# The last stage of a mixture-of-experts layer: gates moved into the experts' results, and gathers that add in the DMA in place of TensorE products

## Chip, cores and metric

One core of a Trainium2 chip runs the whole layer as one program. The metric is device time in microseconds (us) of that core. Three runs of the kernel before took 1682.93, 1690.5 and 1692.47 us; the median, 1690.5 us, is the time before.

## What is computed

The reference is a backbone layer: modulation, a mixer of gated DeltaNet and differential attention heads, a LayerNorm, and a hierarchical mixture of experts (the best of 4 groups, then 2 of the 8 experts in it) with a second LayerNorm. All is f32. What matters here is the end, for 1024 tokens of 1024 features:

```python
# gate: (tokens, 2), the two softmax weights of a token's experts
y[t]  = gate[t, 0] * expert[e0](h[t]) + gate[t, 1] * expert[e1](h[t])
x     = layer_norm(alpha * x + g2 * y, ln2_g, ln2_b)       # alpha = 2 ** 0.25
```

`layer_norm` subtracts the mean and divides by sqrt(variance + eps). Scaling its whole input by 1/alpha gives the same output if eps is divided by alpha squared.

## The kernel before

The program is a list of phases with a barrier of all engines between them; in each phase every engine has its own list of instructions, written out by hand, and semaphores tie them together. An engine works through its list in order, so a wait holds up all that stands behind it. Two phases are touched, `routed_experts` (which is `routing` and `experts` in one block) and `combine`.

**routing** (from line 2371) sorts the 2048 picks (8 tiles of 128 tokens, two picks each) by expert, in blocks of 32 rows; four blocks make a quad of 128 rows. VectorE computes for each pick the quad (`part_of`), the place in it (`in_part`) and, as 0/1 tables, `is_part` (128 x 16 picks x 24 quads) and `row_hot` (128 x 16 picks x 128 places). TensorE multiplies `row_hot` with `part_hot` (line 2581, 16 products in fp32r), which gives the token of each place in each quad, `tok`. VectorE then computes the gates (2546 to 2550) and copies `ranks` (2552), which releases `routed`. SP asks for the weights of the first two experts when `planned` comes (2344, 2348: gate, up and down, 2 MB each), and GpSimd gathers the first two quads of x by `tok` (2436).

**experts** (from 2609): SP waits for `routed` and asks for the third expert's weights and then one expert after the other, each time waiting until the buffer that it fills has been copied out. TensorE turns a gathered quad of x (2745), multiplies it with the hidden weights (2753) and, after SiLU on ScalarE (2813) and the product on VectorE (2879), with the down weights (2765). VectorE copies the hidden weights from the landing buffer (2863, and 2903 for the first expert), ScalarE the down weights (2820, 2846). `keep_y` (line 2875) multiplies the down result by `rep_g`, the modulation gate g2, and ScalarE's queue stores each quad in the scratch tensor `yb` in HBM (2838). There is room for 24 quads, and those not used are filled with zeros by SP (2722). When the last weights are copied, SP loads the residual rows `x1` (8 tiles, 4 MB) and the LayerNorm rows `late_ln` and counts them on `early`.

**combine** (from 2916): per tile of 128 tokens GpSimd gathers the two picked rows of `yb` into `y1` and `y2` (2957, 16 gathers of 128 rows of 4 KB), all issued in a row. VectorE writes the diagonals `by_alpha` and `by_gate` (2987, 2988), and TensorE forms alpha * x1 + gate0 * y1 + gate1 * y2 in PSUM as products with them (2970, 2980, 2981; four tiles are held at a time). VectorE takes the statistics (2995, 2997), centres and multiplies by ln2_g (3001); ScalarE takes the root (3021). Tiles 0, 1 and 7 are finished by VectorE (3010), tiles 2 to 6 (`BY_POOL`) are scaled by ScalarE (3026) and get ln2_b added by GpSimd (2961), which comes behind all gathers in its list. SP stores the tiles in order (2949).

Of the kernel before, what the change touches and what calls it, by code (L numbers as in the profile page):

```python
# [42 lines left out]
COUNT = 96  # L43
SMALL = COUNT + P
# [2323 lines left out]
def routing(m, block):  # L2368
# [12 lines left out]
    m.keep["raw_loaded"] = {n: [m.sem(f"w_{n}_loaded{u}", lasting=True) for u in range(k)] for n, k in (("hidden", SLOTS), ("down", 2))}  # L2381
    rep_g = m.keep["rep_g"] = m.sb("rep_g", [P, D // SUBS])
# [28 lines left out]
    is_part = m.sb("r_is_part", [P, PICKS, QUADS])  # L2411
    dve_did, act_did, rounded, counted, chosen, keyed, sorted_, placed_, based = (
# [27 lines left out]
    def _(dve):  # L2440
# [106 lines left out]
        link(ts(v["den"][:, :], v["e2"][:, :], 1.0, None, ALU.add))  # L2547
# [4 lines left out]
        cp(ranks[0:1, :], m.psum[0:1, 5 * NC:5 * NC + RANKS]).then_inc(routed, 1)  # L2552

# [10 lines left out]
    @block.tensor  # L2564
    def _(pe):
        ones, before = sums_of[:, 0, :], sums_of[:, 1, :]
        every = choice.M[:, :, :].rearrange("p t e -> p (t e)")
        pe.wait_ge(rounded, 1)
        pe.wait_ge(chosen, 1)
        nc.tensor.matmul(m.bank(1, TL * NE), ones, every, start=True, stop=True).then_inc(counted, 1)  # L2570
        nc.tensor.matmul(m.bank(0, TL * NE), before, every, start=True, stop=True)
        pe.wait_ge(keyed, 1)
        nc.tensor.matmul(m.bank(3, NE), ones[0:NE, :], before_key[0:NE, :], start=True, stop=True).then_inc(sorted_, 1)
        pe.wait_ge(placed_, 1)
        nc.tensor.matmul(m.bank(4, NE), ones[0:NE, :], before_pos[0:NE, :], start=True, stop=True).then_inc(based, 1)
        pe.wait_ge(ordered, 1)
        nc.tensor.matmul(m.psum[0:1, 6 * NC:6 * NC + P], lists[:, 0:1], m.keep["ident"], start=True, stop=True).then_inc(order_turned, 1)
        for n in range(PICKS):
            if n % TL == 0:
                pe.wait_ge(picked, n // TL + 1)  # L2580
            last = nc.tensor.matmul(m.bank(2, QUADS), row_hot[:, n, :], part_hot[:, n, :], start=(n == 0), stop=(n == PICKS - 1))
        last.then_inc(token_summed, 1)
        pe.wait_ge(listed, 1)
        nc.tensor.matmul(m.psum[0:1, 5 * NC:5 * NC + P], lists[:, 1:2], m.keep["ident"], start=True, stop=True).then_inc(turned, 1)
    m.top = top
# [14 lines left out]
def experts(m, block):  # L2600
# [19 lines left out]
    xm = [m.sb(f"i_xm{u}", [P, KD, P]) for u in U2]  # L2620
    rep_g, run_mod, mod_ready = m.keep["rep_g"], m.keep["run_mod"], m.sem("i_mod_ready")
# [75 lines left out]
    def _(sp):  # L2697
        sp.wait_ge(routed, 1)
        experts_ = sp.value_load(plan[0:1, PLAN_EXPERTS:PLAN_EXPERTS + 1], min_val=2, max_val=NE)
# [155 lines left out]
    def _(dve):  # L2855
# [15 lines left out]
        def keep_y(b, i, u, s):  # L2871
            dve.wait_ge(used["down"], b * KE + KE)
            if s == 0:
                dve.wait_ge(stored[u], 16 * SUBS * i)
            nc.vector.tensor_tensor(yo[u][:, s, :], down_bank(s), rep_g[:, :], ALU.mult).then_inc(y_kept, 1)
# [31 lines left out]
        ahead = [after, look(2)]  # L2907
        mix(0, 0)
        blocks(dve, block=body)
# [6 lines left out]
def combine(m):  # L2916
    nc, d, gate, row, ident = m.nc, m.dram, m.keep["gate"], m.keep["row"], m.keep["ident"]
    x1, rep_ln, early = m.keep["x1"], m.keep["late_ln"], m.keep["early"]
    m.top, m.limit = m.after_rows, COLD
    y1, y2, acc = ([m.sb(f"j_{n}{t}", [P, D]) for t in range(TL)] for n in ("y1", "y2", "acc"))  # L2920
    m.top, m.limit = COLD + 4 * D * (TL + 2), 229312
    by_gate, by_alpha = m.sb("j_by_gate", [P, 2, TL, P]), m.sb("j_by_alpha", [P, P])
# [3 lines left out]
    diagonal, summed, std, own = (m.sem("j_" + n) for n in ("diagonal", "summed", "std", "dve_link"))  # L2926
    stats, centred, inverted, scaled, dve_ready, pool_ready = (m.sem("j_" + n) for n in ("stats", "centred", "inverted", "scaled", "dve_ready", "pool_ready"))
    out = d["out"].rearrange("(t p) n -> t p n", p=P)
    HELD = 4
# [4 lines left out]

    def sums(t):
        return m.psum[:, 2 * (t % HELD) * NC:2 * (t % HELD) * NC + D]

    with nc.Block() as block:  # L2938
# [25 lines left out]
        def _(pe):  # L2964
            halves = [slice(c * NC, (c + 1) * NC) for c in range(2)]
            pe.wait_ge(diagonal, 1)
            pe.wait_ge(early, 16 * (TL + 1))
            def residual(t):
                for here in halves:
                    nc.tensor.matmul(sums(t)[:, here], by_alpha[:, :], x1[t][:, here], start=True, stop=False)  # L2970

            for t in range(HELD):
                residual(t)
            for t in range(TL):
                if t >= HELD:
                    pe.wait_ge(centred, t - HELD + 1)
                    residual(t)
                pe.wait_ge(gathered[t], 32)
                for here in halves:
                    nc.tensor.matmul(sums(t)[:, here], by_gate[:, 0, t, :], y1[t][:, here], start=False, stop=False)  # L2980
                    nc.tensor.matmul(sums(t)[:, here], by_gate[:, 1, t, :], y2[t][:, here], start=False, stop=True).then_inc(summed, 1)  # L2981

        @block.vector
        def _(dve):
            link = Link(dve, own)
            tt, stt = nc.vector.tensor_tensor, nc.vector.scalar_tensor_tensor
            nc.vector.tensor_scalar(by_alpha[:, :], ident, ALPHA, None, ALU.mult)  # L2987
            tt(by_gate[:, :, :, :].rearrange("p j t n -> p (j t) n"), ident.unsqueeze(1).to_broadcast([P, 2 * TL, P]),  # L2988
               gate[:, :, :].rearrange("p j t -> p (j t)").unsqueeze(2).to_broadcast([P, 2 * TL, P]), ALU.mult).then_inc(diagonal, 1)
# [58 lines left out]
def constants():  # L3048
# [19 lines left out]
    small[:, 69] = NORM_EPS  # L3068
    ids = (np.arange(P)[:, None] + P * np.arange(TL)[None, :]).astype(np.float32)
# [48 lines left out]
```

## Time and profile before

| | us |
|---|---|
| time before, median of three runs | 1690.5 |
| the profiled execution, its own time | 1683.64 |
| span of its trace | 1681.9 |
| TensorE busy (89% of the span) | 1495.7 |
| VectorE busy (55%) | 927.6 |
| ScalarE busy (41%) | 694.2 |
| GpSimd busy (12%) | 209.9 |

The profile is of one execution; its times count from the start of the span. PE is TensorE's products, PEld its weight loads, DVE VectorE, ACT ScalarE, POOL GpSimd, SP the engine that mostly issues DMAs; a "q" behind a name is the engine's queue of instructions. "L2957" is a line of the kernel before. In a row of instructions in order of time the first two numbers are start and length, and the bracket at the end is the idle time before and what ended it. A product of f32 shows as two records. "issue" means that the engine waited for nothing that the profile shows. The granted clock is a share of TensorE's 2.4 GHz: 1.00, or 0.50 for 1.2 GHz.

Routing ends near 1156 us, the experts run from there to 1618, the last rows of `yb` are stored by about 1625, and the last stage starts behind its barrier at 1628.

### The profile page before, as it was taken

How to read it: one execution, taken by the hardware profiler on the slowest of the kernel's cores; microseconds unless marked ns; L12 is line 12 of the kernel's file. 1: busy time of each engine (PE TensorE's matmuls, PEld its weight loads, DVE VectorE, ACT ScalarE, POOL GpSimd, SP SyncE). 2: the span in 40 equal slices, each digit the busy share in tenths (PEclk: the TensorE clock that was granted, in tenths of full speed). 3: DMA queues.
4: the chain of work that ended last, by engine and by line, in shares of the span. 5: the costliest groups of instructions: out<-in, count | busy, mean ns of one | idle time of the engine just before them, and what ended most of it. 6: DMA issues, size and time to landing. Idle time of an engine off the chain costs nothing. (4 is left out here: it accounts for less than half of the span.)

```text
span 1681.9 us, 46845 instructions
## 1 busy us (share of the span) xinstructions
PE 1495.7 (89%) x19436; PEld 1102.2 (66%) x19436; DVE 927.6 (55%) x1855; ACT 694.2 (41%) x1585; POOL 209.9 (12%) x274
## 2 busy tenths in 40 slices
PE   5799998999977899986999989964999999998768
PEld 3578886779967788874666668852656565665433
DVE  6798762332115556558989957865151553444416
ACT  5444431012235455534767745532141433533311
POOL 0000001000034445324000000000000000000024
PEclk8899999999987999997999989985999999999989
DMA  9312324542133345213011024417849789999976
GB/s 369 114 63 95 100 79 161 201 157 76 50 108 116 109 116 142 85 54 122 20 44 51 7 92 176 163 67 287 350 166 379 268 333 418 414 420 418 370 259 242
DMA packets 115265, 305.31 MB, mean 182 GB/s; under 512 B 11010, under 2 KB 57682, under 8 KB 106074
## 3 DMA queue, kind: packets, MB, share of 16 engines
q1 hardware_dynamic: 93178, 244.95, 38.7%
q0 software_dynamic: 10336, 46.67, 7.8%
q10 hardware_dynamic: 11520, 10.49, 2.0%
q8 instruction: 160, 2.62, 0.6%
q14 instruction: 71, 0.58, 0.1%
HBM read 256.41 MB, written 45.67 MB: 180 GB/s over the span
## 5 line engine op out<-in xcount | busy, mean ns | idle before, releaser
L2753 PE MATMUL psum<-now_hidden,i_xm 128*32 128x256 f32 x4992 | 291.9, 387 | 13.0 <-DVE now_hidden L2863 12.2
L2753 PEld LDWEIGHTS psum<-now_hidden,i_xm 128*32 128x32 f32 x4992 | 162.1, 112 | 125.5 <-DVE now_hidden L2863 16.1
L2765 PE MATMUL psum<-now_down,i_hT 128*32 128x256 f32 x2464 | 147.1, 379 | 3.1 <-ACT now_down L2820 3.0
L2879 DVE TENSOR_TENSOR i_h<-i_silu,psum 128x128 f32<-128x128 f32 x78 | 22.2, 285 | 203.0 <-ACT i_silu L2813 203.0
L2863 DVE COPY now_hidden<-raw_hidden 128x1024 f32 x168 | 104.2, 691 | 27.1 <-DMA raw_hidden<-in_w_up 18.9
L2765 PEld LDWEIGHTS psum<-now_down,i_hT 128*32 128x32 f32 x2464 | 79.7, 110 | 57.2 <-ACT now_down L2820 5.0
L2803 ACT ACTIVATE i_xm<-psum,run_mod 128x128 f32<-128x128 f32 x163 | 63.2, 455 | 121.8 <-issue 81.8
L124 PE MATMUL psum<-hT_head,wm_head 128*128 128x512 f32 (+1 forms) x256 | 96.9, 378 | 11.2 <-DVE hT_rest L415 6.9
L1918 PE MATMUL psum<-dkT,f_qT 64*128 64x512 f32 (+1 forms) x384 | 89.7, 575 | 17.4 <-ACT f_E L1968 14.9
L1968 ACT ACTIVATE f_E<-psum,f_mx 128x1280 f32<-128x1280 f32 (+2 forms) x96 | 92.9, 972 | 18.6 <-DVE f_mx L2029 17.7
L124 PE MATMUL psum<-hT_head,wm_rest 128*128 128x512 f32 (+1 forms) x256 | 95.4, 373 | 0.0
L124 PE MATMUL psum<-hT_rest,wm_head 128*128 128x512 f32 (+1 forms) x256 | 95.1, 371 | 0.0
L2813 ACT ACTIVATE i_silu<-psum 128x128 f32<-128x128 f32 x78 | 21.7, 278 | 176.1 <-PE psum L2753 176.1
L1940 PE MATMUL psum<-dv,f_AT 128*128 128x128 f32 x640 | 85.0, 281 | 4.7 <-DVE f_o L2049 4.7
L2820 ACT ACTIVATE now_down<-raw_down 128x1024 f32 x84 | 81.9, 1048 | 10.6 <-DMA raw_down<-in_w_down 6.1
L1940 PEld LDWEIGHTS psum<-dv,f_AT 128*128 128x128 f32 x640 | 78.9, 197 | 6.4 <-DVE f_o L2049 6.4
L124 PE MATMUL psum<-wt_rest,hT_head 128*128 128x512 f32 x208 | 81.7, 393 | 0.0
L1974 ACT ACTIVATE f_AT<-psum 128x512 f32<-128x512 f32 (+1 forms) x96 | 50.5, 527 | 66.4 <-PE psum L1930 66.4
L1499 ACT ACTIVATE e_pc<-psum 128x128 f32<-128x128 f32 x100 | 26.5, 285 | 123.6 <-PE psum L1359 122.7
L662 DVE SCALAR_TENSOR_TENSOR conv<-padded,cw,conv 128x1282 f32<-128x1282 f32 x48 | 74.6, 1555 | 1.7
L2732 POOL DMA_INDIRECT i_x<-xn,tok x20 | 18.9, 945 | 408.6 <-PE psum L2745 408.6
L2028 DVE TENSOR_REDUCE f_mx<-psum 128x1 f32<-128x768 f32 x64 | 60.8, 951 | 13.0 <-PE psum L1918 13.0
(378 smaller groups left out, 3027.6 us busy)
## 6 DMA issues: line engine op xcount, KB each, us to landing
raw_hidden<-in_w_gate SPq DMA_DIRECT2D x22, 2048.0 KB, 24.9
raw_hidden<-in_w_up SPq DMA_DIRECT2D x22, 2048.0 KB, 30.4
raw_down<-in_w_down SPq DMA_DIRECT2D x22, 2048.0 KB, 21.1
wa_late<-in_w_ada POOLq DMA_DIRECT2D x16, 1024.0 KB, 5.6
yb<-i_y ACTq DMA_DIRECT2D x80, 128.0 KB, 10.0
wa<-in_w_ada SPq DMA_DIRECT2D x8, 1024.0 KB, 13.6
wt<-in_w_in SPq DMA_DIRECT2D x4, 2048.0 KB, 9.1
wm<-in_w_in SPq DMA_DIRECT2D x12, 512.0 KB, 4.0
```

The lines of the kernel that those rows point to most:

```text
L124: last = nc.tensor.matmul(out, a, b, start=(first and n == 0), stop=(final and n == 2))
L662: ins = nc.vector.scalar_tensor_tensor(y, padded[u][:, j:j + wide], cw[:, c * CONV + j:c * CONV + j + 1], y, ALU.mult, ALU.add)
L1918: last = nc.tensor.matmul(scores(c, key, key + w), qT[t % 2][rows, h, :], dkT[rows, h, key:key + w], start=True, stop=True)
L1940: last = nc.tensor.matmul(m.bank(7, P, h * P), AT[n % 2][:, t, :], dv[:, t, h * P:(h + 1) * P], start=(t == 0), stop=(t == TT - 1))
L1968: nc.scalar.activation(E[n % 2][c][:, a:z], scores(c, a, z), ACT.Exp, bias=mx[n % 2][c][:, 2:3], scale=SC, accum_out=rs[n % 2][c][:, part: ...
L1974: nc.scalar.activation(AT[n % 2][:, t0:t0 + w, :].rearrange("p t n -> p (t n)"), m.bank(6, w * P), ACT.Copy).then_inc(kept[g], 1)
L2028: link(nc.vector.tensor_reduce(x[:, 1:2], scores(c, NC, TOK), AX, ALU.max))
L2753: last = nc.tensor.matmul(by_blocks(hidden_bank(s)[j * SUB:(j + 1) * SUB, :]), xm[u][:, k, s * SUB:(s + 1) * SUB], columns_of(now["hidden" ...
L2765: last = nc.tensor.matmul(down_bank(s)[j * SUB:(j + 1) * SUB, :], hT[s % 2][:, k * SUB:(k + 1) * SUB], now["down"][:, k, j * WIDE:(j + 1) ...
L2803: last = nc.scalar.activation(xm[u][:, k, :], m.bank(k // 4)[:, k % 4 * P:(k % 4 + 1) * P], ACT.Identity, scale=run_mod[:, 1, k:k + 1], bi ...
L2820: nc.scalar.activation(now["down"][:, k, :], down_slot(place, k), ACT.Copy).then_inc(copied["down"], 1)
L2863: nc.vector.tensor_copy(now["hidden"][:, :, k, :], loaded[:, :, k, :]).then_inc(copied["hidden"], 1)
```

## The change

In routing, TensorE also computes the gate of each place in each quad (16 products of `row_hot` with `part_gate`, now in f32, then 16 products with pieces of the identity that bring it to one column per block), and VectorE keeps it as `gate_col`. The gates are divided by alpha: `den` is multiplied by alpha. `keep_y` multiplies by that column beside `rep_g`. In the last stage the residual tile itself, `x1`, becomes `acc`: the two gathers of a tile add to it in the DMA. The second gather of a tile waits until the first has landed; `LEAD` = 3 sets how many first gathers go ahead. TensorE has nothing left in this stage. The eps of this LayerNorm is divided by alpha squared (`late_eps`). SP waits for `gate_turned` before it asks for the third expert's weights.

```diff
 routing
-        link(ts(v["den"][:, :], v["e2"][:, :], 1.0, None, ALU.add))
+        link(ts(v["den"][:, :], v["e2"][:, :], 1.0, ALPHA, ALU.add, ALU.mult))
...
         cp(ranks[0:1, :], m.psum[0:1, 5 * NC:5 * NC + RANKS]).then_inc(routed, 1)
+        flat_gate = gate[:, :, :].rearrange("p j t -> p (j t)")
+        tt(part_gate[:, :, :], is_part[:, :, :], each_pick(flat_gate, QUADS), ALU.mult).then_inc(gated, 1)
+        dve.wait_ge(gate_summed, 1)
+        cp(gate_quads[:, :], m.bank(7, QUADS)).then_inc(gate_kept, 1)
...
+        pe.wait_ge(gated, 1)
+        for n in range(PICKS):
+            last = nc.tensor.matmul(m.bank(7, QUADS), row_hot[:, n, :].bitcast(F32), part_gate[:, n, :], start=(n == 0), stop=(n == PICKS - 1))
+        last.then_inc(gate_summed, 1)
+        pe.wait_ge(gate_kept, 1)
+        for s in range(SUBS):
+            for j in range(SUBS):
+                last = nc.tensor.matmul(m.bank(7, QUADS, P + s * QUADS)[j * SUB:(j + 1) * SUB, :], m.keep["ident"][:, s * SUB:(s + 1) * SUB],
+                                        gate_quads[:, :], start=True, stop=True, tile_position=(0, j * SUB))
+        last.then_inc(gate_turned, 1)
 experts
         sp.wait_ge(routed, 1)
+        sp.wait_ge(gate_turned, 1)
...
-            nc.vector.tensor_tensor(yo[u][:, s, :], down_bank(s), rep_g[:, :], ALU.mult).then_inc(y_kept, 1)
+            nc.vector.scalar_tensor_tensor(yo[u][:, s, :], down_bank(s), gate_col[:, b:b + 1], rep_g[:, :], ALU.mult, ALU.mult).then_inc(y_kept, 1)
...
+        dve.wait_ge(gate_turned, 1)
+        nc.vector.tensor_copy(gate_col[:, :].rearrange("p (q s) -> p s q", s=SUBS),
+                              m.bank(7, BLOCKS, P).rearrange("p (s q) -> p s q", s=SUBS)).then_inc(gate_ready, 1)
         mix(0, 0)
+        dve.wait_ge(gate_ready, 1)
         blocks(dve, block=body)
 combine
-            for t in range(TL):
-                for j, y in enumerate((y1, y2)):
-                    pool.indirect_dma_start(out=y[t][:, :], out_offset=None, in_=d["yb"],
-                                            in_offset=bass.IndirectOffsetOnAxis(ap=row[:, j, t:t + 1], axis=0)).then_inc(gathered[t], 16)
+            def add_pick(t, j):
+
+                if j:
+                    pool.wait_ge(gathered[t], 16)
+                pool.indirect_dma_start(out=acc[t][:, :], out_offset=None, in_=d["yb"],
+                                        in_offset=bass.IndirectOffsetOnAxis(ap=row[:, j, t:t + 1], axis=0),
+                                        compute_op=ALU.add).then_inc(gathered[t], 16)
+
+            pool.wait_ge(early, 16 * (TL + 1))
+            for t in range(TL + LEAD - 1):
+                if t < TL:
+                    add_pick(t, 0)
+                if t >= LEAD - 1:
+                    add_pick(t - LEAD + 1, 1)
             for t in BY_POOL:
                 pool.wait_ge(scaled, BY_POOL.index(t) + 1)
                 nc.gpsimd.tensor_tensor(acc[t][:, :], acc[t][:, :], rep_ln[:, 1, :], ALU.add).then_inc(pool_ready, 1)
-        @block.tensor
...
-            nc.vector.tensor_scalar(by_alpha[:, :], ident, ALPHA, None, ALU.mult)
...
             def measure(t):
+                dve.wait_ge(gathered[t], 32)
                 for c in range(2):
-                    dve.wait_ge(summed, 2 * t + c + 1)
-                    last = nc.vector.bn_stats(st[:, c, :], sums(t)[:, c * NC:(c + 1) * NC])
+                    last = nc.vector.bn_stats(st[:, c, :], acc[t][:, c * NC:(c + 1) * NC])
...
-                stt(acc[t][:, :], sums(t), mv[t][:, 0:1], rep_ln[:, 0, :], ALU.subtract, ALU.mult).then_inc(centred, 1)
+                stt(acc[t][:, :], acc[t][:, :], mv[t][:, 0:1], rep_ln[:, 0, :], ALU.subtract, ALU.mult).then_inc(centred, 1)
...
-                nc.scalar.activation(sd[t][:, :], mv[t][:, 1:2], ACT.Sqrt, bias=m.keep["eps_ln"]).then_inc(std, 1)
+                nc.scalar.activation(sd[t][:, :], mv[t][:, 1:2], ACT.Sqrt, bias=late_eps).then_inc(std, 1)
```

## Rows read from the trace of the kernel before

**Rows 1.** the chain that ended last, last stage: start us, length us, engine, tile and line
```profile
1628.35 2.21 DVE j_by_gate L2988
...
1630.60 9.43 PE psum L2970 x16
...
1673.51 0.87 PE psum L2981 x2
...
1674.41 0.71 DVE j_st L2995
...
1677.90 0.66 DVEq L2938
```

**Rows 2.** stretches of the last stage: busy us of each engine, clock, DMA share, GB/s
```profile
1628.00:1632.00 4.00, 1.40 (x2) 0.83 (x3) 2.43 (x2) 1.28 (x1) 2.95 (x2) 0.50 0.00 0
1632.00:1656.00 24.00, 24.00 (x53) 10.45 (x52) 12.83 (x21) 2.33 (x5) 14.79 (x16) 0.93 0.99 374
1656.00:1675.00 19.00, 18.37 (x43) 7.79 (x41) 11.16 (x19) 5.47 (x7) 10.97 (x5) 1.00 0.34 135
...
1650.00:1652.00 2.00, 2.00 (x6) 0.87 (x5) 1.97 (x4) 0.00 (x0) 0.48 (x1) 1.00 1.05 426
```

**Rows 3.** DMA queue and issues, 1600 to 1685: size and us to landing
```profile
q0 software_dynamic: 2304, 8.39, 26.2%
...
out<-j_acc SPq DMA_DIRECT2D x7, 512.0 KB, 4.6
...
out<-j_acc SPq DMA_DIRECT2D x2, 256.0 KB, 2.0
j_y<-yb,row POOLq DMA_INDIRECT x16, 6.6
```

**Rows 4.** instructions in order of time, GpSimd: first and last of the 16 gathers
```profile
1628.75 2.62 POOL L2957 DMA_INDIRECT j_y<-yb,row  x1 [43.27 <-POOLq L3040]
...
1649.54 0.94 POOL L2957 DMA_INDIRECT j_y<-yb,row  x1 [0.30 <-issue]
```

**Rows 5.** groups of instructions in the last stage
```profile
L2961 POOL TENSOR_TENSOR j_acc<-j_acc,j_rep_ln 128x1024 f32<-128x1024 f32 x5 | 11.7, 2345 | 13.0 <-ACT j_acc L3026 13.0
...
L3001 DVE SCALAR_TENSOR_TENSOR j_acc<-psum,j_mv,j_rep_ln 128x1024 f32<-128x1024 f32 x8 | 10.3, 1284 | 0.3
```

**Rows 6.** instructions in order of time, VectorE, the same stretch
```profile
1149.20 0.56 DVE L2518 TENSOR_TENSOR r_is_part<-r_part_of,small 128x384 f32<-128x384 f32 x1
...
1156.35 0.25 DVE L2552 CAST ranks<-psum 1x100 int32<-1x100 f32 x1 [0.26 <-DVE gate L2550]
...
1159.44 4.91 DVE L2903 COPY now_hidden<-raw_hidden 128x1024 f32<-128x1024 f32 x8 [2.63 <-DMA raw_hidden<-in_w_up]
```

**Rows 7.** instructions in order of time, TensorE, from routing to the first experts
```profile
1151.34 3.59 PE L2581 MATMUL psum<-r_part_hot,r_row_hot 128*128 128x24 f32 x16 [6.70 <-DVE r_row_hot L2523]
...
1163.52 1.95 PE L2745 MATMUL psum<-mask,i_x 128*128 128x128 f32 x8 [8.08 <-issue]
1166.17 6.04 PE L2753 MATMUL psum<-now_hidden,i_xm 128*32 128x256 f32 x64 [0.70 <-ACT i_xm L2803]
...
1173.23 3.66 PE L2753 MATMUL psum<-now_hidden,i_xm 128*32 128x256 f32 x64
```

**Rows 8.** instructions in order of time, ScalarE, the same stretch
```profile
1165.57 2.91 ACT L2803 ACTIVATE i_xm<-psum,run_mod 128x128 f32<-128x128 f32 x8 [26.18 <-PE psum L2745]
...
1173.57 0.28 ACT L2813 ACTIVATE i_silu<-psum 128x128 f32<-128x128 f32 x1
```

**Rows 9.** stretches of the experts' stage, columns as in rows 2
```profile
1163.00:1170.00 7.00, 5.78 (x44) 3.37 (x48) 1.34 (x3) 4.43 (x10) 0.95 (x1) 0.50 1.04 428
1180.00:1240.00 60.00, 60.00 (x1076) 36.51 (x1072) 16.01 (x42) 10.12 (x29) 2.47 (x3) 1.00 0.61 239
...
1500.00:1600.00 100.00, 86.92 (x1452) 50.52 (x1448) 43.07 (x92) 37.12 (x69) 3.78 (x4) 0.95 0.97 396
```

**Rows 10.** one line (2875) in the experts' stage: shortest, median, longest ns
```profile
L2875 DVE TENSOR_TENSOR i_y<-psum,rep_g x77: 384/424/426, 1178.7 to 1617.7; 128x256 f32<-128x256 f32 x77
```

More of the change, by code:

```diff
@@ L43 @@
 COUNT = 96
+LATE_EPS = 71
 SMALL = COUNT + P
@@ L2381, in routing @@
     m.keep["raw_loaded"] = {n: [m.sem(f"w_{n}_loaded{u}", lasting=True) for u in range(k)] for n, k in (("hidden", SLOTS), ("down", 2))}
+    gate_turned = m.keep["gate_turned"] = m.sem("r_gate_turned")
     rep_g = m.keep["rep_g"] = m.sb("rep_g", [P, D // SUBS])
@@ L2411, in routing @@
     is_part = m.sb("r_is_part", [P, PICKS, QUADS])
+    part_gate = m.sb("r_part_gate", [P, PICKS, QUADS])
+    gate_quads = m.sb("r_gate_quads", [P, QUADS])
+    gated, gate_summed, gate_kept = (m.sem("r_" + n) for n in ("gated", "gate_summed", "gate_kept"))
     dve_did, act_did, rounded, counted, chosen, keyed, sorted_, placed_, based = (
@@ L2620, in experts @@
     xm = [m.sb(f"i_xm{u}", [P, KD, P]) for u in U2]
+    gate_col, gate_turned, gate_ready = m.sb("i_gate_col", [P, BLOCKS]), m.keep["gate_turned"], m.sem("i_gate_ready")
     rep_g, run_mod, mod_ready = m.keep["rep_g"], m.keep["run_mod"], m.sem("i_mod_ready")
@@ L2916, in combine @@
 def combine(m):
-    nc, d, gate, row, ident = m.nc, m.dram, m.keep["gate"], m.keep["row"], m.keep["ident"]
-    x1, rep_ln, early = m.keep["x1"], m.keep["late_ln"], m.keep["early"]
+    nc, d, row = m.nc, m.dram, m.keep["row"]
+    acc, rep_ln, early = m.keep["x1"], m.keep["late_ln"], m.keep["early"]
+    late_eps = m.keep["small"][:, LATE_EPS:LATE_EPS + 1]
     m.top, m.limit = m.after_rows, COLD
-    y1, y2, acc = ([m.sb(f"j_{n}{t}", [P, D]) for t in range(TL)] for n in ("y1", "y2", "acc"))
-    m.top, m.limit = COLD + 4 * D * (TL + 2), 229312
-    by_gate, by_alpha = m.sb("j_by_gate", [P, 2, TL, P]), m.sb("j_by_alpha", [P, P])
     st = m.sb("j_st", [P, 2, 6])
@@ L2925, in combine @@
     gathered, stored = ([m.sem(f"j_{n}{t}") for t in range(TL)] for n in ("gathered", "stored"))
-    diagonal, summed, std, own = (m.sem("j_" + n) for n in ("diagonal", "summed", "std", "dve_link"))
+    std, own = m.sem("j_std"), m.sem("j_dve_link")
     stats, centred, inverted, scaled, dve_ready, pool_ready = (m.sem("j_" + n) for n in ("stats", "centred", "inverted", "scaled", "dve_ready", "pool_ready"))
     out = d["out"].rearrange("(t p) n -> t p n", p=P)
-    HELD = 4
+    LEAD = 3
     BY_POOL = (2, 3, 4, 5, 6)
@@ L2933, in pieces @@
         return [slice(0, D)] if t < TL - 1 else [slice(0, NC), slice(NC, D)]
-    def sums(t):
-        return m.psum[:, 2 * (t % HELD) * NC:2 * (t % HELD) * NC + D]
     with nc.Block() as block:
@@ L2961, in _ @@
                 nc.gpsimd.tensor_tensor(acc[t][:, :], acc[t][:, :], rep_ln[:, 1, :], ALU.add).then_inc(pool_ready, 1)
-        @block.tensor
[L2964 to L2981, printed above, removed]
         @block.vector
@@ L2985, in _ @@
             link = Link(dve, own)
-            tt, stt = nc.vector.tensor_tensor, nc.vector.scalar_tensor_tensor
-            nc.vector.tensor_scalar(by_alpha[:, :], ident, ALPHA, None, ALU.mult)
-            tt(by_gate[:, :, :, :].rearrange("p j t n -> p (j t) n"), ident.unsqueeze(1).to_broadcast([P, 2 * TL, P]),
-               gate[:, :, :].rearrange("p j t -> p (j t)").unsqueeze(2).to_broadcast([P, 2 * TL, P]), ALU.mult).then_inc(diagonal, 1)
+            stt = nc.vector.scalar_tensor_tensor
             dve.wait_ge(early, 16 * (TL + 1))
             def measure(t):
+                dve.wait_ge(gathered[t], 32)
                 for c in range(2):
-                    dve.wait_ge(summed, 2 * t + c + 1)
-                    last = nc.vector.bn_stats(st[:, c, :], sums(t)[:, c * NC:(c + 1) * NC])
+                    last = nc.vector.bn_stats(st[:, c, :], acc[t][:, c * NC:(c + 1) * NC])
                 link(last)
@@ L3068, in constants @@
     small[:, 69] = NORM_EPS
+    small[:, LATE_EPS] = LN_EPS / ALPHA ** 2
     ids = (np.arange(P)[:, None] + P * np.arange(TL)[None, :]).astype(np.float32)
```

## Prediction

> **What bounds the kernel now.** I read the chain that ended last, then the stretches of the last stage with engine and DMA shares, then the groups of instructions there, the DMA issues, and at last the stretch between routing and the first expert, because the change adds work to it.
>
> The chain of the last stage is TensorE's [rows 1]. It starts when the gate diagonals are written (1630.60) and runs without a gap to 1674.38: 43.8 us of products that weight and add two gathered tiles and the residual, 0.86 us for each pair of records once the clock is at its upper level. The first eight products (16 records, since an f32 product shows as two) took 9.43 us, 0.59 per record against 0.43 later. Behind it come the last tile's statistics and shaping and a store, 1674.41 to the span's end at 1681.9: 7.5 us.
>
> The DMA bound lies close beside it. From 1632 to 1656 the DMA is busy 0.99 of the time at 374 GB/s [rows 2]: 9.0 MB in 24 us, of which the 16 gathers are 8.39 MB [rows 3]. One plain gather of 524 KB therefore costs 1.40 us of DMA time. GpSimd issues them at one per 1.25 us, from 1628.75 to 1649.54 with a first one of 2.62 [rows 4]. After 1656 the DMA falls to a share of 0.34 and TensorE alone sets the pace [rows 2]. So if TensorE goes, some 18 us are open (1656 to 1674), less what the next engine needs.
>
> **The change part by part.**
>
> *Removed from the last stage:* 48 products and the two diagonal writes (2.5 us before the first product). All 43.8 us of the chain go, and what comes next decides.
>
> *VectorE* keeps its work. Per tile: two bn_stats of 0.71 [rows 1], an aggregate, the centring of 1.28 [rows 5] and a reciprocal, some 2.85 us, and 1.3 more for the tiles that it shapes. Eight tiles make some 26 us. Its operands move from PSUM to SBUF; I cost that at nothing, as it isn't the bound in any case below.
>
> *GpSimd* gets an order with waits: A is a tile's first pick, B its second; A0 A1 A2 B0 A3 B1 ... A7 B5 B6 B7. Each B waits for its own A to land. Queued behind the last B on the same engine are the five additions of 2.35 us [rows 5], whose tiles' stores SP issues in order. So the end is: A7 landed + 1.25 (issue of B7) + 5 x 2.35 + 4.6 for the store of tile 6 + some 1.3 until the span ends (the last VectorE write ended at 1678.56, a 256 KB store lands in 2.0 [rows 3], the span ended at 1681.9) = A7 + 18.9 us, unless tile 7 itself is later. In the kernel before these additions ran while TensorE was still at work; that cover is gone.
>
> *An adding gather.* The trace has none. From below: nothing more than the plain 1.40 us. From above: three times it, 4.2 us, if reading the source, reading the destination and writing follow each other. I take 2.8 us: the shares show the 16 DMA engines full with one stream read and one written [rows 2]; an add must also read the destination tile, and another 524 KB read costs what the first costs, while the writing stays beside it.
> Sum: 16 x 2.8 = 44.8, and two stores (tiles 0 and 1, the only ones not behind GpSimd's queue) of 1.4 each: the last byte is there at 1632.0 + 47.6 = 1679.6. A7 is the fourth from the end, 8.4 us earlier, and lands some 1.6 us after its data (half of what a 4.6 us store has beyond 1.4 us of data): 1672.8. Plus 18.9: 1691.7. Tile 7 lands at 1681.2 and needs 7.5 + 0.7 (both halves' statistics now come after the landing): 1689.4, earlier. So the stage ends 9.8 us later than before.
>
> The Trainium skill, page Collectives: The Full Stack, section Part 3: Why 7× under link rate, speaks against this change too: a reduce in the DMA takes two source reads on one ring, and so ran at half of a copy's rate (62.28 against 32.35 GB/s). No row of this trace shows an adding transfer; by its ratio of 1.93 a gather would take an estimated 2.7 us and the whole change +10 us; by the plain row, 1.40 us, it would be -7.0, the first rival below.
>
> *Routing and the first expert.* After the copy of the ranks (1156.35 + 0.25) VectorE forms gate times is_part, the shape of the 0.56 us row [rows 6]: 1157.2. TensorE would be idle until 1163.52 [rows 7]; into this gap go 16 products with 128 weight columns. As fp32r the same 16 took 3.59 us; in f32 each is two records: 7.2 us, to 1164.4. VectorE, now waiting for that sum, stands ahead of its own copies of the first weights (they ran from 1159.44 for 4.91 us); after 0.4 us for the kept sum they run 1165.3 to 1170.2. Then 16 products with 32 weight columns, 32 records at 0.094 (the 6.04 us row of 64): 3.0 us, so the first turning of x begins at 1167.8 instead of 1163.52: +4.3. ScalarE's string from there to the first SiLU (1165.57 to 1173.57 [rows 8]) shifts along. On the other side, TensorE is now busy from 1157.2. Before, it worked at a granted clock of 0.50 from 1163 to 1170 (1.2 of 2.4 GHz) [rows 9], and the first expert block took 6.04 us where the second took 3.66 [rows 7]. If the clock rises earlier by the new work, the second set of products, the turning and the first block get back up to 5 us, which ends at -0.7. I take +1.5, near the middle: both ends hang on when the clock rises, and no row of this stretch settles that.
> SP's new wait delays the third expert's loads to some 1168. That costs nothing: the first two experts' loads (six of 2 MB, 12.6 MB, asked for from 1147 on) keep the DMA full until about 1177 at the 428 GB/s of this stretch, its share 1.04 [rows 9]. The shift itself goes through to the end: TensorE is full from 1180 to 1240, and from 1500 to 1600, where it is 87% busy and the DMA 0.97, loads wait for buffers that TensorE freed [rows 9].
>
> *The gate in the experts' results:* a scalar_tensor_tensor in place of a tensor_tensor of 0.424 us, x77 [rows 10]. The one form took 1.28 us for 1024 columns [rows 5], the other 2.21 for 2048 [rows 1], so 256 columns differ by 0.04 us at most; VectorE is idle three quarters of 1180 to 1240 [rows 9], TensorE asks for it two blocks later: nothing. If that cover went, 77 x 0.04 = 3.1 us.
>
> **Sum:** +9.8 + 1.5 = +11.3 us, for the profiled execution 1683.64 to 1694.9. That execution lies 6.9 us under the median shown (1690.5); on the median, 1701.8 us.
>
> **The rivals.**
> *The add is free* (not slower). The gathers keep 1.40 us. Place: the DMA engines' read side; it decides where a gather costs under about 1.9 us. GpSimd then sets the pace: A7 is the 13th issue, 1628.75 + 2.62 + 0.30 + 11 x 1.25 = 1645.4, and B0 waits some 2.5 us for A0 to land, so 1647.9; landing 6.6 us later [rows 3], 1654.5; plus 18.9: 1673.4, or -8.5, and -7.0 with the routing. For it: the engines have some room over the mean pace, 426 GB/s between 1650 and 1652 [rows 2]. Against: the DMA share is already 0.99 at 374. The gain would be less than the 18 us that are open, because GpSimd's additions now follow its gathers.
> *Something between*, 2.1 us: the last byte at 1668.4, A7 at 1663.7, end 1682.6: +0.7, with the routing +2.2, no difference. For it: the destination is read in SBUF, not in HBM, so the second read may be the cheaper one. Against: the full shares don't tell the two apart.
> *Dearer than two streams*, 4.2 us: last byte 1702, tile 7 lands at 1703.6, end 1711.8: +29.9, +31.4 with the routing. For it: nothing in the trace overlaps a read and a write of one tile. Against: the wait of B for A leaves four gathers in flight, so one gather's latency is covered.
> That TensorE's work doesn't really vanish is true in part: 32 products of it stand in routing, counted above.
>
> **How the numbers follow.** The forecast 0.46, free 0.24, between 0.14, dearer 0.16. A measurement of this kernel can tell about 0.5% (8.4 us) from no change. Of the forecast some 0.29 lies above that and 0.17 below, since a routing cost of -0.7 or a gather of 2.5 us brings it under; of the free case about half lies beyond -8.4 (front at its lower end), 0.13, and 0.11 within. Faster 0.13, same 0.17 + 0.14 + 0.11 = 0.42, slower 0.29 + 0.16 = 0.45. The range reaches from the free case with the lower front (-9.2, 1681.3, rounded to 1682) to the forecast with a gather of 3.2 us and the upper front (+20 or so, 1711); outside lies most of the dearer case. The forecast's own range is 1695 to 1711.
>
> **What would show each step.** Right: DMA share near 1.0 from 1632 to about 1680 in the last stage with half of the bytes per us; gathers spaced about 2.8 us; the chain through GpSimd's waits for gathered tiles and its additions. Wrong: the DMA share falling well under 0.9 while gathers are open (latency, not streams), GpSimd issuing every 1.25 us (the add is free), or the first SiLU over 5 us later than 1173.57 (the front is mis-sized).

## The result and the profile after

The changed kernel took 1704.99 us (median of 6 runs, 1699.43 to 1712.31), the kernel before, run beside it, 1687.93 us (6 runs, 1682.93 to 1692.47). The ratio is 1.010, with an interval of 1.008 to 1.012: slower by 17.1 us, where the forecast was 11.3. The profiled execution took 1712.31 us (span 1710.4).

The end of the chain that ended last has no product of TensorE any more:

```profile
1661.46 13.53 DMA j_x<-yb,row
1674.98 0.26 issue
1675.24 13.51 DMA j_x<-yb,row
1688.75 0.02 issue
1688.77 1.30 DVE j_st L3002 x2
...
1690.34 5.79 DVE j_x L3008
...
1697.66 3.22 DVE j_x L3008
...
1702.42 3.22 DVE j_x L3008
...
1706.50 0.66 DVEq L2958
```

Two things are to be seen. Gathers (`j_x` is the residual tile, now the sum) stand where the products stood [rows 1], and one of them is 13.5 us on its way. Behind them comes VectorE's centring, L3008, an instruction of 1.28 us before [rows 5], at 5.79, 3.22 and 3.22 us. The second was not in the forecast.

The stretches of the last stage, with the columns of [rows 2]:

```profile
1645.00:1648.00 3.00, 0.00 (x0) 0.00 (x0) 0.00 (x0) 1.28 (x1) 1.94 (x2) 0.50 0.00 0
1648.00:1660.00 12.00, 0.00 (x0) 0.00 (x0) 0.00 (x0) 0.00 (x0) 9.32 (x7) 0.50 1.04 187
1660.00:1690.00 30.00, 0.00 (x0) 0.00 (x0) 18.06 (x29) 4.92 (x8) 15.51 (x11) 0.50 1.06 226
1690.00:1710.40 20.40, 0.00 (x0) 0.00 (x0) 16.91 (x16) 3.18 (x5) 9.71 (x5) 0.50 0.49 175
```

With gathers alone on it the DMA is full (a share of 1.04) at 187 GB/s, half of the 374 of [rows 2]. The queue that gathers use says the same, from 1640 to 1712:

```profile
q0 software_dynamic: 2304, 8.39, 60.7%
...
j_x<-yb,row POOLq DMA_INDIRECT x16, 10.6
```

60.7% of 72 us, shared by 16 gathers, is 2.73 us of packet time each; [rows 3] give 26.2% of 85 us, or 1.39 us each, for the same bytes. The ratio is 1.96. The landing came 10.6 us after the issue, against 6.6.

The span is 28.5 us longer than that of before. 9.4 us of this lie ahead of all that the change touches: routing's first product (L2570 in before) began at 1145.86 in this execution and at 1136.47 in that of before, and over all profiled executions that followed it lay anywhere from 1136.8 to 1145.7. So I compare pieces, each from a start of its own: the front (that product to the first product with hidden weights) took 31.20 us against 29.70; the experts (from there to the issue of the last quad's first store to `yb`) 458.72 against 452.20; the tail (first gather to the end) 64.65 against 53.15. That is +1.5, +6.5 and +11.5; the short wait between experts and tail makes up the difference to 28.5.

### The profile page after: what moved, and what is told of

Read it like the earlier page. It is cut to its first block and busy times, and to the rows that moved or that the text cites. A ratio compares the mean times of both kernels' runs of the same rounds, so it can differ in the third digit from the quotient of the medians.

```text
span 1710.4 us, 46784 instructions
## 1 busy us (share of the span) xinstructions
PE 1466.1 (86%) x19404; PEld 1096.2 (64%) x19404; DVE 939.2 (55%) x1856; ACT 693.7 (41%) x1585; POOL 218.0 (13%) x274
## 5 line engine op out<-in xcount | busy, mean ns | idle before, releaser
L2774 PE MATMUL psum<-now_hidden,i_xm 128*32 128x256 f32 x4992 | 291.4, 386 | 13.1 <-DVE now_hidden L2884 11.5
L125 PE MATMUL psum<-hT_head,wm_head 128*128 128x512 f32 (+1 forms) x256 | 96.8, 378 | 11.3 <-DVE hT_rest L416 6.9
```

The lines of the kernel that those rows point to most:

```text
L125: last = nc.tensor.matmul(out, a, b, start=(first and n == 0), stop=(final and n == 2))
L2774: last = nc.tensor.matmul(by_blocks(hidden_bank(s)[j * SUB:(j + 1) * SUB, :]), xm[u][:, k, s * SUB:(s + 1) * SUB], columns_of(now["hidden" ...
```

## Experiments

Twelve kernels were profiled, two of them (before and changed) twice. This table has the pieces in us; "two waits" are TensorE's for copied down weights, about 95 and 230 us after the first hidden product.

```
kernel                     front   experts  two waits     tail
before                     29.70   452.20   0.82  0.89   53.15
before, again (e8)         29.71   451.69   0.71  1.11   53.36
changed                    31.20   458.72   2.63  2.33   64.65
changed, again (e4)        31.21   454.52   2.28  2.06   64.89
e1 ln2_g in PSUM           31.21   458.73   2.31  2.33   59.72
e2 plain gathers           31.21   455.98   2.43  2.19   46.34
e3 all shaped by VectorE   31.21   455.93   2.40  2.19   62.14
e5 gates only              31.18   457.52   2.16  2.11   52.23
e6 adds only               29.75   451.95   0.83  0.73   63.82
e7 two tiles by VectorE    29.72   456.50   0.77  0.91   46.64
e9 factor form only        30.06   452.80   1.01  1.18   52.56
e10 late loads only        29.83   451.67   1.03  0.89   53.01
e11 code shift, before     29.71   455.12   1.95  2.04   53.33
e12 code shift, changed    32.59   452.42   1.22  1.03   64.84
```

### The halves of the change: e5, e6, and both kernels again

e5 is the kernel before with the gates formed in routing and multiplied into `yb`, and its last stage with a plain identity in place of the gate diagonals. e6 is the changed kernel without any of routing's gates.

```diff
 e5, against before (and all of routing's and the experts' edits of the change)
-            nc.vector.tensor_scalar(by_alpha[:, :], ident, ALPHA, None, ALU.mult)
+            nc.vector.tensor_scalar(by_alpha[:, :], ident, 1.0, None, ALU.mult)
...
-               gate[:, :, :].rearrange("p j t -> p (j t)").unsqueeze(2).to_broadcast([P, 2 * TL, P]), ALU.mult).then_inc(diagonal, 1)
+               ident.unsqueeze(1).to_broadcast([P, 2 * TL, P]), ALU.mult).then_inc(diagonal, 1)
 e6, against the changed kernel (and without the gate products)
-        sp.wait_ge(gate_turned, 1)
...
-            nc.vector.scalar_tensor_tensor(yo[u][:, s, :], down_bank(s), gate_col[:, b:b + 1], rep_g[:, :], ALU.mult, ALU.mult).then_inc(y_kept, 1)
+            nc.vector.tensor_tensor(yo[u][:, s, :], down_bank(s), rep_g[:, :], ALU.mult).then_inc(y_kept, 1)
```

> One part of the change alone: gates multiplied into the experts' results, with the last stage of before (plain gathers, TensorE sums, now with identities instead of gates). By my sum this costs +1.5 us (-0.7 to +4.6), ratio 1.000 to 1.002. Rival (the gates in the experts' stage cost as much as the profile suggests, +8 us): ratio about 1.005.

> The other part alone: the last stage of the changed kernel on routing and experts of before; it leaves the gates out of the result. The last stage alone should carry +11.5 us (65.4 against 53.8): ratio 1.006 to 1.008. Rival (the gates' part carries half): the ratio is 1.005 or less.

> The kernel before unaltered, to have the stages of a second execution: if executions differ ahead of routing by themselves, its routing starts 2 us or more away from the first; the last stage is 53.8 us within 0.5.

> The changed kernel unaltered, for how far its stages differ between executions. If the 9.4 us that came before routing and the 6.5 us in the experts' stage are of one execution and not of the change, the start of routing lies 5 to 12 us earlier here and the experts' stage (first hidden product to last store) is 3 to 6 us shorter; the last stage is 65 us again. If they belong to the change, both are within 1 us of the first execution.

Gates only: 1691.07 us, ratio 1.0031 (1.0012 to 1.0050). Adds only: 1700.1 us, ratio 1.0077 (1.0057 to 1.0097). The two repeats, one run each, took 1686.57 and 1707.75 us. The gates alone came out between the two values expected (1.000 to 1.002, and 1.005), the adds alone where they were expected. The halves add up to the whole, and the table says where each lies: the adds in the tail (63.82), the gates in the front (31.18) and in two waits of the experts (2.16 and 2.11). The front's +1.5 us is in every kernel with gates, to 0.03 us. In e4 the two tests of its expectation disagree: routing began at 1145.67, as in the first execution, but the experts were 4.2 us shorter.

### The add against a plain copy: e2

```diff
 e2, against the changed kernel
-                                        in_offset=bass.IndirectOffsetOnAxis(ap=row[:, j, t:t + 1], axis=0),
-                                        compute_op=ALU.add).then_inc(gathered[t], 16)
+                                        in_offset=bass.IndirectOffsetOnAxis(ap=row[:, j, t:t + 1], axis=0)).then_inc(gathered[t], 16)
```

> The changed kernel with its 16 gathers as plain copies, waits and order kept; it leaves out the adding, so that each tile holds its second pick alone. Two-stream theory: DMA moves 370 to 410 GB/s while gathers are open instead of 187 to 226, all have landed some 27 us after the stage's start instead of 45 to 47, GpSimd's first part takes 1.25 us per issue instead of 1.85; the stage takes some 46 to 50 us, less than the 53.8 of before, with the last centrings still long by the port. Rival (the wait of the second pick for the first sets the pace): GB/s stay near 200 with a DMA share well under 1 and the stage stays over 60 us.

It took 1689.89 us, ratio 1.0016 (0.9999 to 1.0034), with a tail of 46.34: 6.8 us under that of before, 18.3 to 18.6 under that of the changed kernel. Its stretches:

```profile
1641.00:1645.00 4.00, 0.00 (x0) 0.00 (x0) 0.00 (x0) 0.77 (x1) 2.84 (x3) 0.50 0.53 147
1645.00:1665.00 20.00, 0.00 (x0) 0.00 (x0) 14.01 (x23) 2.60 (x6) 12.00 (x12) 0.50 0.99 368
1665.00:1687.00 22.00, 0.00 (x0) 0.00 (x0) 17.49 (x22) 5.50 (x8) 16.07 (x6) 0.50 0.55 211
```

Without the addition (a tile then holds its second pick alone), but with the same order, waits and queue, the full DMA moves 368 GB/s. So neither the waits of the second gathers nor the latency made the gathers of the changed kernel slow; the addition did. This is also the rival "the add is free" played through: it has 6.8 us less in the tail, where that rival said 8.5, and as a whole it still is no faster than before. One expectation held only in part: the last centrings took 1.75 to 1.76 us here, not the 3.22 to 5.79 of the changed kernel; the next section comes back to that.

### The slow centring: e1 and e3

Beside the slow centrings GpSimd was at work, in order of time:

```profile
1686.54 1.54 POOL L2979 DMA_INDIRECT j_x<-yb,row  x1 [3.47 <-DMA j_x<-yb,row]
1687.52 7.52 POOL L2991 TENSOR_TENSOR j_x<-j_x,j_rep_ln 128x1024 f32<-128x1024 f32 x3
1697.46 2.34 POOL L2991 TENSOR_TENSOR j_x<-j_x,j_rep_ln 128x1024 f32<-128x1024 f32 x1 [2.43 <-ACT j_x L3033]
1702.22 2.34 POOL L2991 TENSOR_TENSOR j_x<-j_x,j_rep_ln 128x1024 f32<-128x1024 f32 x1 [2.42 <-ACT j_x L3033]
```

The centring of 5.79 us began at 1690.34, inside three additions that ended at 1695.04, and ended 1.09 us after them. That of 1697.66 began 0.20 us into an addition of 2.34 us and ended 1.08 us after it; the third is the same. Each time it looks as if the work, 1.28 us alone, was done behind the addition. e2 fits: its centring of 1.76 us began late in an addition that ended at 1669.65, and ended 1.08 us after it.

```profile
1668.98 1.76 DVE L3007 SCALAR_TENSOR_TENSOR j_x<-j_x,j_mv,j_rep_ln 128x1024 f32<-128x1024 f32 x1
```

So what a centring loses depends on when it meets an addition; why that of 5.79 us let two more additions go first stays open. In the kernel before the same form with PSUM as its first operand kept its 1.28 us (the group's mean is 1284 ns [rows 5]), also inside an addition:

```profile
1655.43 2.35 POOL L2961 TENSOR_TENSOR j_acc<-j_acc,j_rep_ln 128x1024 f32<-128x1024 f32 x1 [4.94 <-ACT j_acc L3026]
```

```profile
1655.64 1.29 DVE L3001 SCALAR_TENSOR_TENSOR j_acc<-psum,j_mv,j_rep_ln 128x1024 f32<-128x1024 f32 x1
```

e1 takes away one of the two SBUF operands: ScalarE copies ln2_g into PSUM while the gathers run. e3 takes away the additions: VectorE shapes all tiles.

```diff
 e1, against the changed kernel
+    ln_w = m.psum[:, 0:D]
...
-                stt(acc[t][:, :], acc[t][:, :], mv[t][:, 0:1], rep_ln[:, 0, :], ALU.subtract, ALU.mult).then_inc(centred, 1)
+                stt(acc[t][:, :], acc[t][:, :], mv[t][:, 0:1], ln_w, ALU.subtract, ALU.mult).then_inc(centred, 1)
...
+            nc.scalar.activation(ln_w, rep_ln[:, 0, :], ACT.Copy).then_inc(ln_kept, 1)
 e3, against the changed kernel
-    BY_POOL = (2, 3, 4, 5, 6)
+    BY_POOL = ()
```

> The changed kernel, but ScalarE copies the row ln2_g into PSUM once and the centring reads it from there, so that it has one operand in SBUF and not two. Port theory (a centring with two SBUF operands and GpSimd's addition can't run at once): all eight centrings take 1.28 us, also those beside GpSimd's additions (they took 5.79, 3.22 and 3.22); the last stage shortens from 65.4 us to some 58 to 60, the ratio to before falls from 1.010 to about 1.006. Rival (the adding transfers slow the reads of the tiles): the last three centrings stay over 3 us and the time stays.

> The changed kernel with all eight tiles finished by VectorE (GpSimd's five additions and ScalarE's five scalings go, VectorE gets five writes of 1.28 more). Port theory: no centring is over 1.3 us. The stores of tiles 2 to 6 now fall among the gathers, five times 1.4 us of DMA, so the gathers end some 6 us later; end of the stage some 60 to 62 us after its start. Rival (transfers slow the centring): the last centrings stay over 3 us, and the stage comes out at 68 or more.

e1 took 1699.72 us, ratio 1.0075 (1.0046 to 1.0105), with a tail of 59.72, 4.9 to 5.2 us shorter. Its additions and some of VectorE's instructions beside them:

```profile
1681.18 12.15 POOL L2992 TENSOR_TENSOR j_x<-j_x,j_rep_ln 128x1024 f32<-128x1024 f32 x5
```

```profile
1684.01 1.28 DVE L3011 SCALAR_TENSOR_TENSOR j_x<-j_x,j_mv,psum 128x1024 f32<-128x1024 f32 x1
...
1687.02 1.28 DVE L3011 SCALAR_TENSOR_TENSOR j_x<-j_x,j_mv,psum 128x1024 f32<-128x1024 f32 x1
...
1689.84 1.28 DVE L3011 SCALAR_TENSOR_TENSOR j_x<-j_x,j_mv,psum 128x1024 f32<-128x1024 f32 x1
...
1691.23 3.32 DVE L3020 SCALAR_TENSOR_TENSOR j_x<-j_x,j_sd,j_rep_ln 128x512 f32<-128x512 f32 x2
```

The additions now follow each other without a gap, and every centring is back at 1.28 us. The last instruction still has two SBUF operands, and while the additions last it is slow (3.32 us for two halves; the changed kernel, with no addition beside them, took 1.42). e3 took 1702.61 us, ratio 1.0096 (1.0066 to 1.0126): all eight centrings are at 1.28 us there as well. Its tail shrinks by only 2.5 to 2.8 us, because with stores of more tiles among the gathers the sixth tile was complete 46.2 us after the first issue, against 43.0 in the changed kernel, and because two of VectorE's five added shapings (1.28 us each) stand behind that tile. Counted as in the expectations the stage took 60.4 us in e1 and 62.9 in e3, a little over what was expected. Both runs point the same way: it is the second SBUF operand beside GpSimd's additions. The Trainium skill, page SBUF — State Buffer, section Who interferes with whom, states that a VectorE instruction with two SBUF inputs contends with a GpSimd instruction that reads SBUF, and calls the pair of ports that both use an exclusive lock. The trace agrees: 5.79 and 3.22 us against 1.28, each ending 1.08 or 1.09 us after an addition.

### What makes the experts slower: e9 to e12

With the gates, TensorE waits twice over 2 us for `now_down`, ScalarE's copy of the down weights; without them 0.7 to 1.2 us. In the changed kernel, TensorE and then ScalarE:

```profile
1264.59 3.64 PE L2774 MATMUL psum<-now_hidden,i_xm 128*32 128x256 f32 x64
1270.85 2.38 PE L2786 MATMUL psum<-now_down,i_hT 128*32 128x256 f32 x32 [2.63 <-ACT now_down L2841]
```

```profile
1262.39 0.79 ACT L2824 ACTIVATE i_xm<-psum,run_mod 128x128 f32<-128x128 f32 x2
1263.11 0.28 ACT L2834 ACTIVATE i_silu<-psum 128x128 f32<-128x128 f32 x1
1266.90 3.89 ACT L2841 ACTIVATE now_down<-raw_down 128x1024 f32 x4 [3.52 <-DMA raw_down<-in_w_down]
```

ScalarE waits for the load; the load is late. Candidates were the new form in `keep_y`, SP's later start on the third expert, and the new code itself. The first two were put alone into the kernel before (a factor of 1.0 in e9; in e10 a wait for the first turned tile).

```diff
 e9, against before
-            nc.vector.tensor_tensor(yo[u][:, s, :], down_bank(s), rep_g[:, :], ALU.mult).then_inc(y_kept, 1)
+            nc.vector.scalar_tensor_tensor(yo[u][:, s, :], down_bank(s), gate_col[:, b:b + 1], rep_g[:, :], ALU.mult, ALU.mult).then_inc(y_kept, 1)
 e10, against before
         sp.wait_ge(routed, 1)
+        sp.wait_ge(x_turned[0], 1)
```

> The kernel before with one part of the gates' half alone: the keeping of an expert's result as scalar_tensor_tensor with a column of ones (0.47 us instead of 0.42, 77 times). Two waits of TensorE for the copied down weights (some 95 and 230 us after the first hidden product) were 0.7 to 0.8 and 0.7 to 1.1 us in four runs without the gates, 2.2 to 2.6 and 2.1 to 2.3 in six with them. If the longer form is the cause, both are over 2 us here and the experts' stage is 455 us or more; if not, both are about 0.8 and the stage is 451 to 456.

> The kernel before with another part alone: SP asks for the third expert's weights only when the first turning of x is done, 29 us after routing's first product instead of 22 (with the gates it was 30.7). If the later request is the cause, the two waits of TensorE for the down weights are over 2 us here; if not, about 0.8 each. If neither this run nor the one with the longer form shows them, the cause is in TensorE's own products of the gates or stays open.

Neither does it: waits of 1.01 and 1.18, and of 1.03 and 0.89 us, experts 452.80 and 451.67 (single runs of 1684.04 and 1688.1 us).

That leaves the code. In the records of single DMA packets, an instruction queue (q8 in the profile's list of queues) brings packets of 16 KB, one about every 4 to 12 us here, each about 1.0 us long. I take it for TensorE's: from 1180 to 1240 in before it brings 9 packets while TensorE has 2148 records and the other engines fewer than 80 together [rows 9]. The late load is the fourth expert's 2 MB of down weights, 512 packets of 4 KB. e11 and e12 add the same 32 small products to the end of routing's list on TensorE, which change nothing that is used: e11 to the kernel before, so that its code is shifted by what the gates add in products, and e12 to the changed kernel, so that its shift is doubled, to about one packet.

```diff
 e11 and e12, against before and against the changed kernel
+        for s in range(2 * SUBS):
+            for j in range(SUBS):
+                nc.tensor.matmul(m.bank(7, QUADS, 3 * P)[j * SUB:(j + 1) * SUB, :], m.keep["ident"][:, s % SUBS * SUB:(s % SUBS + 1) * SUB],
+                                 m.keep["ident"][:, 0:QUADS], start=True, stop=True, tile_position=(0, j * SUB))
```

> The kernel before with 32 more small products (128 x 24 of the identity, into an unused part of PSUM) on TensorE in its idle gap of routing: as many TensorE instructions as the gates' products have, and nothing else of the change. In six runs with the gates a 16 KB packet of the instruction queue lay inside the load of the fourth expert's down weights, 4.4 to 5.1 us after its first packet, and one DMA engine's share of that load came 1.1 to 1.5 us after the other fifteen; in six runs without, these packets lay 1.6 us ahead of the load and 7.7 to 8.2 us after its start, and all shares came within 0.5 us. Code theory (8 KB more instructions move TensorE's instruction fetches against the loads): the packet lies at 4 to 5 us here, the two waits of TensorE for the down weights rise from 0.7 to 1.1 to over 2 us each. Rival (the gates' data or waits do it): packet and waits stay as before.

> The changed kernel with the same 32 small products more, in the gap ahead of the gates' products: together 16 KB of instructions over the kernel before, one whole packet, so the fetches should stand against the loads as they did before. Code theory: the two waits fall from over 2 us to about 0.8, the experts' stage from 454.5 to 458.7 to some 452 to 455, the ratio from 1.010 to about 1.008. Rival: waits and ratio stay at those of the changed kernel.

From the packet records of that load, times in us from its first packet, code packets from -2 to +9:

```
kernel                code packets at      last ten of the 512 packets end at
before                -1.66, +7.72         5.85 ... 6.06
before, again (e8)    -1.58, +8.21         5.85 ... 6.01
changed               +4.63                6.46, 6.60, 6.75, 6.91, 7.07 ... 7.86
gates only (e5)       +4.42                6.09, 6.21, 6.25, 6.37, 6.53 ... 7.32
e11                   +4.78                5.87, 5.95, 6.02, 6.11, 6.24, 6.57 ... 7.21
e12                   -1.48, +7.88         6.18 ... 6.42
```

Where a code packet falls inside the load, the last packets come in one row, 0.16 us apart, over 1.1 to 1.4 us. That is how they would come if one of the 16 DMA engines alone, delayed by the code, had its share left; the records don't name the engine. Where the code packet falls outside, all end together. The second wait goes the same way: in e11 and in the six executions with gates (e12 aside) a code packet begins 3.9 to 4.8 us into the load that the wait is for, and the load takes 7.25 to 7.60 us; in e12 and in the six without gates (e11 aside) none begins inside it, and it takes 6.05 to 6.37. TensorE's first wait goes with its load, in the repeat of before (e8), in e11 and in e12:

```profile
1262.13 1.93 PE L2765 MATMUL psum<-now_down,i_hT 128*32 128x256 f32 x32 [0.71 <-ACT now_down L2820]
```

```profile
1260.47 1.93 PE L2769 MATMUL psum<-now_down,i_hT 128*32 128x256 f32 x32 [1.95 <-ACT now_down L2824]
```

```profile
1265.05 1.93 PE L2790 MATMUL psum<-now_down,i_hT 128*32 128x256 f32 x32 [1.22 <-ACT now_down L2845]
```

e11 has no gate at all and the waits of the gates; e12 has all of the gates and nearly the waits of before, and its experts take 452.42 us. All of TensorE's idle time in the experts' stage says it too: 18.1 us on average in the six executions with gates and 15.6 in the six without, 17.6 in e11 and 15.9 in e12. e11's single run took 1686.72 us. e12 took 1700.18 us, ratio 1.0075 (1.0050 to 1.0100), although its front is 1.4 us longer. The Trainium skill, page Runtime: NRT & Kernel Launch, section Instruction fetch mechanics, says that each sequencer refills its instructions through a DMA queue of its own in blocks of 16 KiB, and that the cost is mostly hidden. The packets here are of that size. The cost wasn't hidden where such a packet lay inside a load that TensorE was about to need: TensorE waited 1.95 to 2.63 us there, against 0.71 to 1.22.

### A version that beats both: e7

The kernel before, but with tiles 0 and 1 summed by VectorE from plain gathers, and alpha times their residual by ScalarE, so that TensorE has six tiles in place of eight.

```diff
 e7, against before
+    BY_DVE = (0, 1)
+    BY_PE = tuple(t for t in range(TL) if t not in BY_DVE)
...
+            def gather_sum(t):
+                dve.wait_ge(grown, t + 1)
+                dve.wait_ge(gathered[t], 32)
+                for j, y in enumerate((y1, y2)):
+                    link(stt(acc[t][:, :], y[t][:, :], gate[:, j, t:t + 1], acc[t][:, :], ALU.mult, ALU.add))
```

> The kernel before, with the sums of tiles 0 and 1 moved from TensorE to VectorE (ScalarE multiplies the residual by alpha, VectorE adds the two gathered tiles with their gates, 2 x 1.28 us each), the other six as before. TensorE's chain shortens by 2 x 5.15 us; VectorE has 2 x 2.6 us more, while it waited for TensorE. If the chain of TensorE is all that bounds the stage, it ends 6 to 10 us earlier, ratio 0.994 to 0.996. Rival (VectorE or the gathers' arrival bounds at once): within 2 us of before.

It took 1683.3 us (12 runs; before 1685.98), ratio 0.9971 (0.9949 to 0.9994), with a tail of 46.64, 6.5 to 6.7 us shorter. The tail kept the lower end of what was hoped for; the whole kept less, a ratio just short of the 0.994 to 0.996 expected. The rival has a part in it: TensorE's first tile is now the third to be gathered, its products with gathered rows begin 14.0 us after the first issue (1638.06 to 1652.10), and only from there TensorE runs almost without a gap to the end of its products.

## Why the prediction came out as it did

The sign held and the time lies in the range; the size, +17.1 for +11.3, was off, because two costs were missing and one term was too dear.

**TensorE's chain leaves: right.** No product stands in the last stage.

**An adding gather at 2.8 us: right, 2.73.** The argument from the full DMA, that another stream read costs what the first did, gave the value. e2 shows that the addition alone makes it; that it is the second read within the addition, no run shows. The ratio to a plain gather is 1.96. The Trainium skill, page Collectives: The Full Stack, section Part 3: Why 7× under link rate, by which the prediction weighed this, has a reduce in the DMA slower than a copy by a ratio of 1.93; the trace agrees.

**The sum of the gathers: 3.3 us too high.** From the first issue to the landing of A7 the sum has 44.0 us (1628.75 to 1672.8); it took 40.8 (1645.75 to 1686.5). 1.0 us is a DMA that filled 2.25 us after the first issue and not 3.25; 0.9 us is 13 gathers at 2.73 and not 2.8. The rest, 1.4 us, is no missing store: the packets of both stores counted ahead lie from 1669.9 to 1679.6, before A7's landing. It is that the 2.73 us are packet time at a DMA share of 1.04 to 1.06; by the clock the 13 gathers took about 2.6 us each.

**"Its operands move from PSUM to SBUF; I cost that at nothing": the step that failed.** The reason given was that VectorE isn't the bound. But what follows A7 was put at 18.9 us and took 23.9 (1686.5 to 1710.4): GpSimd's additions held up VectorE's centrings, and ScalarE, which scales between them, passed the delay on, so that GpSimd waited 2.4 us for it twice; tile 7, behind the slow centrings, ended last. e1 gives 4.9 to 5.2 us back, and what follows A7 took 18.5 us in it (1680.2 to 1698.7), close to the sum. So the tail's error is -3.3 + 5.0 = +1.7: +11.5 where 9.8 was forecast, near by luck, by two misses that mostly cancel.

**The front: the value right, by luck.** +1.5 us, within 0.03 us in six executions. The first products took what was worked out, the second ones less, and the clock did not rise earlier:

```profile
1166.52 7.02 PE L2596 MATMUL psum<-r_part_gate,r_row_hot 128*128 128x24 f32 x32 [1.68 <-DVE r_part_gate L2559]
1173.82 0.64 PE L2601 MATMUL psum<-r_gate_quads,mask 128*32 128x24 f32 x32 [0.28 <-DVE r_gate_quads L2561]
1174.39 1.97 PE L2766 MATMUL psum<-mask,i_x 128*128 128x128 f32 x8
```

7.02 us for 7.2; 0.64 for 3.0, because the 0.094 us per record was that of products with 256 columns, and these have 24. The turning of x took 1.97 us, as in [rows 7] (1.95): the granted clock went from 0.50 to 1.00 34.2 us after routing's first product, against 34.6 in before, and over all executions with gates 34.2 to 37.2 us after it, without them 33.5 to 34.7. The +1.5 was taken as the middle between +4.3 and a clock that gives up to 5 us back; the shorter second set made it, not the clock.

**The gates in the experts' results cost nothing: right for the instruction, wrong for the half as a whole.** The new form is 60 ns longer, not 40:

```profile
L2896 DVE SCALAR_TENSOR_TENSOR i_y<-psum,i_gate_col,rep_g x77: 441/484/485, 1188.6 to 1635.1; 128x256 f32<-128x256 f32 x77
```

against 424 in [rows 10], and hidden, as e9 shows (experts 452.80); SP's later loads are free, as e10 shows (451.67). But nothing in the prediction counted the code. The two waits sum to 4.6 us on average over the six executions with gates (e12 aside) and to 1.8 over the six without (e11 aside): 2.8 us more, of which other waits of the stage give 0.3 back. With the front the two waits make 4.3 of the 5.1 us of e5 (interval 2.0 to 8.4).

**Added up:** 1.5 + 2.8 + 11.5 = 15.8 us of the 17.1 measured; the sum lies inside the ratio's interval (8 to 12 thousandths, 13.5 to 20.3 us). The experts as a whole differ more from run to run (452 to 457 us without gates, e7 at the top), so that TensorE's waits, not that column, are the evidence. **Open:** why routing starts up to 9 us apart although all kernels have the same instructions ahead of it (in kernels with and without gates most of the spread arises between 440 and 800 us), and whether the gates have a share in that (the six executions with them average 1142.7, the six without 1139.1, and the ranges overlap). e2 speaks for a share: its pieces give -6.8 + 1.5 + 2.8 = -2.5 us, and the whole came out at +2.7 (-0.2 to +5.7).

## What to carry to other kernels

Moving a sum into the DMA did not pay where the DMA had no room: a gather that adds took the DMA twice as long as one that copies, and this stage's DMA was full. By these numbers it wants a stage whose DMA is less than half full; no run here has such a stage. Where an operand moves from PSUM to SBUF, look at what GpSimd does at that time, not only at how busy VectorE is. And where a part that should cost nothing costs some us far from its edit, look at single packets: the edit may have moved the code's own packets into a load that has no slack.

## What the hardware showed that I had not expected

- Where a packet of code (16 KB, about 1.0 us) fell inside a load of 2 MB, the load's last packets came 1.1 to 1.4 us late, and TensorE waited 2.4 and 2.2 us on average in place of 0.9 and 0.95 at two places 138 us apart.
- GpSimd was busy 1.54 us for issuing an adding gather, against 0.94 for a copying one [rows 4], with the same 0.30 us between two.
- The first 32 records after the wait of 2.63 us took 2.38 us, 1.91 to 1.93 elsewhere; the granted clock from 1269.4 to 1279.4 was 0.83. So a wait can cost more than its own length.
